# A decoder layer on eight cores: memory-token RMSNorm and transpose moved into the phase-1 pipeline through a DRAM scratch

**Trace summary.** The page is one execution under the profiler, slowest core; times in us unless marked ns, Lnnn a source line. Parts: engine busy times, 40 slices in busy tenths (PEclk is TensorE's granted clock), DMA queues, the critical chain, the costliest instruction groups (busy, mean ns, idle before and its releaser), DMA issues.

```text
span 2198.5 us, 38407 instructions; the slowest of 8 cores (2183.9 to 2198.5 us)
## 1 busy us (share of the span) xinstructions
PE 1803.1 (82%) x13316; PEld 1039.7 (47%) x13460; DVE 1006.1 (46%) x1430; ACT 781.2 (36%) x1232; POOL 184.4 (8%) x189
## 2 busy tenths in 40 slices
PE   3589999999999999999839989834388867788886
PEld 1244444445455444444315438612166656566532
DVE  2112233323333333322001999064388878888433
ACT  3112333323323333222000112221278866788411
POOL 3000000000000000000001111000023200122000
PEclk9789999999999999999969999976599988999998
DMA  9923144433344443411175675533232295230233
GB/s 231 183 49 114 40 144 144 141 84 105 123 136 133 144 144 112 148 58 39 39 145 63 73 115 68 77 81 58 68 103 88 90 188 139 88 83 13 74 119 134
DMA packets 133753, 229.70 MB, mean 104 GB/s; under 512 B 51904, under 2 KB 99648, under 8 KB 119360
## 3 DMA queue, kind: packets, MB, share of 16 engines
q1 hardware_dynamic: 59984, 153.14, 22.2%
q0 software_dynamic: 73584, 74.09, 19.6%
HBM read 216.11 MB, written 51.51 MB: 122 GB/s over the span
## 4 chain that ended last, share of the span: by engine, by line
PE 65%; DMA 12%; DVE 8%; ACT 7%; issue 6%; another core or an unknown queue 1%; POOL 1%; SPq 0%; DVEq 0%; ACTq 0%; POOLq 0%
PE pmm L353 20%; PE pmm L331 19%; PE pmm L453 7%; PE pacc L775 6%; ACT pTb L748 4%; PE pmm L464 3%; PE pS L715 3%; PE pT L245 2%; DMA wb<-w_in 2%; DMA wk<-w_in 2%; DMA xo<-x_own 2%; DMA hTo<-hscr 1%; DMA gh<-gscr 1%; DVE xo L852 1%; DVE yfox L789 1%
## 5 line engine op out<-in xcount | busy, mean ns | idle before, releaser
L331 PE MATMUL pmm<-hT,wk 128*128 128x512 bf16 x2000 | 449.4, 384 | 55.6 <-DMA wk<-w_in 27.4
L353 PE MATMUL pmm<-wv,hT 128*128 128x512 bf16 x1984 | 449.2, 382 | 18.9 <-DMA wv<-w_in 15.4
L748 ACT ACTIVATE pTb<-Sb 128x512 bf16<-128x512 f32 x576 | 348.1, 629 | 54.5 <-DVE Sb L735 19.7
L331 PEld LDWEIGHTS pmm<-hT,wk 128*128 128x128 bf16 x2048 | 200.7, 99 | 296.5 <-issue 67.7
L353 PEld LDWEIGHTS pmm<-wv,hT 128*128 128x128 bf16 x2048 | 199.2, 98 | 250.1 <-issue 23.1
L775 PE MATMUL pacc<-Vh,pTb 128*128 128x129 bf16 x2304 | 237.6, 227 | 69.2 <-ACT pTb L748 55.5
L745 DVE TENSOR_TENSOR Sb<-pS,biasall 128x512 f32<-128x512 f32 x448 | 277.4, 682 | 0.5
L715 PE MATMUL pS<-qh,KT 128*128 128x128 bf16 x2304 | 232.8, 226 | 18.4 <-DMA KT<-kscr 18.4
L362 DVE CAST vst<-pmm 128x512 bf16<-128x512 f32 x64 | 44.4, 693 | 379.2 <-PE pmm L353 357.0
L453 PE MATMUL pmm<-hTo,wb 128*128 128x512 bf16 x751 | 171.3, 386 | 50.1 <-DMA hTo<-hscr 42.2
L775 PEld LDWEIGHTS pacc<-Vh,pTb 128*128 128x128 bf16 x2304 | 150.7, 100 | 126.2 <-issue 93.3
(11 more groups left out here) (127 smaller groups left out, 1222.2 us busy)
## 6 DMA issues: line engine op xcount, KB each, us to landing
xb<-x_all SPq DMA_DIRECT2D x64, 1024.0 KB, 11.3
wb<-w_in POOLq DMA_DIRECT2D x36, 512.0 KB, 5.8
vscr<-vst POOLq DMA_DIRECT2D x16, 1032.0 KB, 7.1
Vh<-vscr SPq DMA_DIRECT2D x16, 1032.0 KB, 6.3
kscr<-kst POOLq DMA_DIRECT2D x16, 1024.0 KB, 5.1
KT<-kscr SPq DMA_DIRECT2D x32, 512.0 KB, 4.7
xb<-x_own SPq DMA_DIRECT2D x8, 1024.0 KB, 14.5
xo<-x_own SPq DMA_DIRECT2D x8, 1024.0 KB, 6.8
```

The costliest lines, as they stand in the source:

```text
L331: sc.op(P, lambda e, k=k, hh=hh, pm=pm, hT=hT: e.matmul(out=pm[:], lhsT=wk[:, k, hh * 128:(hh + 1) * 128], rhs=hT[:, k, :], start=(k == 0) ...
L353: sc.op(P, lambda e, k=k, i=i, cg=cg, pm=pm, hT=hT: e.matmul(out=pm[:], lhsT=hT[:, k, i * 128:(i + 1) * 128], rhs=wv[:, k, cg * 512:(cg + ...
L748: sc.op(A, lambda e: e.activation(out=pTb[p4][:], in_=Sb[s3][:], func=AF.Exp), reads=[r_Sb[s3]], writes=[r_pTb[p4]])
```

**Old kernel.**

| what | value |
|---|---|
| device time, median of 2 executions (lowest to highest) | 2324.42 us (2202.67 to 2446.16) |
| the profiled execution, device time | 2200.0 us |
| its span on the slowest core (eight cores: 2183.9 to 2198.5) | 2198.5 us |
| TensorE busy | 1803.1 us, 82% |
| VectorE busy | 1006.1 us, 46% |
| ScalarE busy | 781.2 us, 36% |
| chain that ended last: TensorE, DMA, VectorE, ScalarE | 65%, 12%, 8%, 7% |

**Computes.**

```python
h = rmsnorm(x, norm_g[l])                      # x (1, 8192, 2048) f32
proj = h @ w_in[l]
(cv_a, cv_b, cv_gate, fq, fk, fv, f_logit, fox_gate, mq, mem_gate) = jnp.split(proj, SPLITS, axis=-1)
...                                            # conv group -> y_conv, forgetting attention -> y_fox
mkv = rmsnorm(mem, mem_norm_g[l]) @ w_mem_kv[l]     # mem (1, 256, 2048): the part that is moved is rmsnorm(mem, ...)
mk, mv = jnp.split(mkv, 2, axis=-1)
y_mem = memory_attention(mq.reshape(B, S, N_MEM_HEADS, HEAD_DIM), mk.reshape(mshp), mv.reshape(mshp))
y_mem = y_mem * jax.nn.silu(mem_gate)
y = jnp.concatenate([y_conv, y_fox, y_mem], axis=-1)
x = x + y @ w_out[l]                           # then a final rmsnorm
```

**Modification.** The two memory tiles are normalised and transposed in chunks 13 and 14 of phase 1, in the place that the own tiles have in chunks 3 to 12, and stored to a new DRAM scratch hmscr. The gains mem_norm_g (128 x 2048 f32, 1 MB) are loaded at the start of phase 1, on SyncE's queue ahead of the first x tiles, and no longer in the memory stage. The memory stage reads hmT from hmscr in one transfer of 1 MB. One of the two K staging buffers of phase 1 is given up.

```diff
+    hmscr = nc.dram_tensor("hmscr", [128, 16, 256], BF16, kind="Internal").ap()
...
-            ksts = [(sb(p1, [128, H, 512], BF16, "kst"), R()) for _ in range(2)]
+            ksts = [(sb(p1, [128, H, 512], BF16, "kst"), R()) for _ in range(1)]
...
+            mg_rep1 = sb(p1, [128, D], F32, "mgrep1"); r_mg1 = R()
+            sc.dma(SY, "c3", mg_rep1[:], mg_rep_d, writes=[r_mg1])
+            r_hmscr = [R(), R()]
+
+            def rms_mem(mt):
+                t = tcn["t"]
+                tcn["t"] += 1
+                slot_of[("mem", mt)] = t
+                hb, r_hb = hbs[t % 4]
+                rmsnorm_tile(xbs[t % NXB], mem[mt * 128:(mt + 1) * 128, :], mg_rep1, r_mg1, hb[:], r_hb, "xb%d" % (t % NXB))
+
+            def tr_mem(mt):
+                t = slot_of[("mem", mt)]
+                hb, r_hb = hbs[t % 4]
+                hso, r_hso = hsos[mt % 2]
+                transpose_tile(hb, r_hb, pT, r_pT, lambda k0, k1, hso=hso: hso[:, k0:k1, :], r_hso, A if (t % 2 == 0) else V)
+                sc.dma(SY, "hso%d" % (mt % 2), hmscr[:, :, mt * 128:(mt + 1) * 128], hso[:], reads=[r_hso], writes=[r_hmscr[mt]])
...
-                kst, r_kst = ksts[g % 2]
+                kst, r_kst = ksts[0]
...
+                    if nchunks == 16 and 13 <= g < 15:
+                        if hh == 0:
+                            rms_mem(g - 13)
+                        if hh == 2:
+                            tr_mem(g - 13)
...
-                sc.dma(G, "kst%d" % (g % 2), kscr[:, :, g * 512:(g + 1) * 512].rearrange("h d t -> d h t"), kst[:],
+                sc.dma(G, "kst0", kscr[:, :, g * 512:(g + 1) * 512].rearrange("h d t -> d h t"), kst[:],
...
-                    mg_rep = sb(mb, [128, D], F32, "mgrep"); r_mg = R()
...
-                    xbs = [(sb(mb, [128, D], F32, "xb"), R(), sb(mb, [128, 4], F32, "ss"), R()) for _ in range(2)]
-                    hbs = [(sb(mb, [128, D], BF16, "hb"), R()) for _ in range(2)]
...
-                    sc.dma(SY, "c3", mg_rep[:], mg_rep_d, writes=[r_mg])
...
-                    for t in range(2):
-                        hb, r_hb = hbs[t]
-                        rmsnorm_tile(xbs[t], mem[t * 128:(t + 1) * 128, :], mg_rep, r_mg, hb[:], r_hb, "mxb%d" % t)
-                        transpose_tile(hb, r_hb, pT, r_pT, lambda k0, k1, t=t: hmT[:, k0:k1, t * 128:(t + 1) * 128], r_hmT, A if t == 0 else V)
+                    sc.dma(SY, "hmT", hmT[:], hmscr, reads=r_hmscr, writes=[r_hmT])
```

More of the change, by code:

```diff
@@ L380, in build_nc @@
                 sc.dma(G, "dbg", dbg[:, 0:8192], hTs[lg][0][:].rearrange("p k t -> p (k t)"), reads=[hTs[lg][1]])
-                sc.dma(G, "dbg", dbg[:, 8192:12288], ksts[lg][0][:].rearrange("p h t -> p (h t)"), reads=[ksts[lg][1]])
                 sc.dma(G, "dbg", dbg[:, 16384:16384 + 512], zcol[:].rearrange("p t h -> p (t h)"), reads=[r_zcol])
```

**After the run.** Faster: a run takes 0.54% less time than it did.

| | before | changed |
|---|---|---|
| device time, median (lowest to highest) | 2205.04 us (2201.69 to 2446.16), 10 executions | 2194.00 us (2190.25 to 2416.64), 11 executions |
| ratio, 95% interval | | 0.9946 [0.9936, 0.9957] |
| the profiled execution, device time | 2200.00 us | 2194.29 us |
| span of its slowest core | 2198.5 us (core 4) | 2192.7 us (core 5) |
| TensorE busy | 1803.1 us | 1813.8 us |

The highest times are executions in which a die was clocked lower; the ratios, and the medians and means of executions named further down, leave them out. The change makes the kernel 0.54% faster, about 12 us.

The account below looks back on a forecast made before the run. Three places, each bound differently: the memory stage by its chain, then w_mem_kv's loads; phase 1 by TensorE; the start by transfers. 13.2 - 3 - 4.2 = 6 us off the profiled 2200.0 us gives 2194 us, range 2182 to 2212 us.

Parts of the forecast that it names:

- The memory stage, 13.2 us saved: Between conv branch and memory attention: memory tiles leave the chain, so the projections start at about 1499 us, not 1512.2.
- The first half: First of the two w_mem_kv loads in the memory stage: estimated at 19.5 us with 1.25 MB of other loads beside it.
- the end of VectorE's bias chain: Memory stage: VectorE's forget-gate bias work was expected to end at 1498 us, close to the landing of w_mem_kv.
- The start, 4.2 us lost: Ahead of the first x tiles: reading 1 MB of memory gains at 249 GB/s delays all that follows by 4.2 us.
- The two tiles in phase 1, 3 us lost: TensorE-bound pipelined phase: each added memory tile lengthens its chunk by at most 1.6 us, about 3 us together.
- The single K buffer, nothing: K staging in phase 1: one buffer has some 30 us, a whole V half, to be stored, and should cost nothing.
- The other side, 2208 us: Strongest opposing case: gains delay x, wk and wv by some 10 us, late weights save only 5 us, tiles cost 3.

**Why the prediction was right in the time, and too small in the gain.**

The main cause of the measured gain: the memory projections start 32.5 us behind the first activation of the memory stage, and no longer 48.0 us. Two things left that stage together. The RMSNorm and the transposes of two tiles left the chain behind the bias table; and 3 MB of loads (gains and memory tokens) gave way to one of 1 MB, so that w_mem_kv, which the projections wait for next, landed 32.1 us behind the first activation and no longer 38.4. By these landings 9.1 us of the stage's 15.5 are the tiles and 6.4 us the loads, an estimate, since no run took the tiles out with exactly the old loads kept. That the loads count is shown: with those 3 MB put back beside the new one, read by nothing, the weights landed at 42.1 us, the projections started at 42.6 us and the kernel took 0.9996 [0.9985, 1.0007] of the time before.

The forecast was 2194 us, and 2194.0 us was measured. That it came out to the microsecond is luck: two errors in it cancel. It took off 6 us from a profiled execution of 2200.0 us; that execution was some 4 us quicker than the median of its job, 2204.3 us, and the change brought 0.54%, about 12 us, on the slowest core (7 to 11 us in the mean of the cores).

Point by point, the terms of the sum, measured as means of the eight cores and of two traces of each kernel:

- *The memory stage, 13.2 us saved.* The mechanism was right: the tiles leave, w_mem_kv is the next limit, and it depends on what is loaded beside it. The size was 15.5 us (48.0 to 32.5). The first half was estimated at 19.5 us and took 17.5, the second at 15.3 and took 14.7. Both estimates rest on the slowest core before, which had the longest of the eight loads (26.3 and 15.3 us; the means were 24.1 and 14.6). The forecast set the end of VectorE's bias chain beside it, as if the start waited for that too; it does not: the projections don't read the table, and they start at 32.5 us while the table is finished at 33.9. The trace's own releaser, a piece of that table which ended at the same moment, would have misled; with the load 10 us later the trace named the load.
- *Behind the projections, nothing in the sum.* The stretch from the projections to the first attention matmul fell by 2.2 us, from 77.4 to 75.2 us (by 1.0 and 3.4 us in the two pairs of traces). 1.3 us of it is a table load of ScalarE: the tiles' square root stood between the forget gate's exponential and the attention's, and each change between the two functions cost a load. This is the term that the prediction left out. ScalarE's table loads in the memory stage, first before, then after (count, busy us, mean ns, idle time ahead):

```profile
L599 ACT ACT_TABLE_LOAD x1 | 1.3, 1283 | 10.4 <-DVE ycT L564 10.4
L233 ACT ACT_TABLE_LOAD x1 | 1.3, 1283 | 0.1
L651 ACT ACT_TABLE_LOAD x1 | 1.3, 1283 | 3.1 <-PE pS L648 3.1
```

```profile
L618 ACT ACT_TABLE_LOAD x1 | 1.3, 1283 | 10.5 <-DVE ycT L587 10.5
```

  The load in front of the memory attention's first exponential is gone, and the time from the start of the last projection matmul to that exponential fell from 2.0 to 0.7 us on the mean of the cores, in both traces of either kernel. The Trainium skill, page "ScalarE: Activation LUTs", section "What ACT_TABLE_LOAD costs", gives 1283 ns for the load and another 1380 ns for a drain; the trace agrees on the 1283 ns, and here only the 1.3 us left the chain.
- *The start, 4.2 us lost.* Right in mechanism and size: the first V matmul came at 109.92 us against 105.97, 4.0 us later (5.1 and 2.9 us in the two pairs). With the gains loaded in chunk 10 it was back at 105.5 us and the mean of the cores' spans fell by 4.5 us; in that job this kernel took 0.9917 [0.9896, 0.9938] of the time before.
- *The two tiles in phase 1, 3 us lost.* Right for their own two chunks: on the slowest core 63.44 and 63.13 us against 61.88, together 2.8 us. Phase 1 as a whole, from its first to its last V matmul, grew by 4.4 us (979.3 to 983.7); without the tiles it lasted 980.7 us. What the forecast lacked is the chunk behind them: TensorE stood still for 1.64 us ahead of chunk 15 where it had been 1.29, and on eight of the sixteen cores in the two traces the granted clock fell to its lower level there (0.54 of full speed over 3.7 us on core 5), so that 16 matmuls took 5.1 us in place of 3.45. That makes chunk 15 0.8 us longer in the mean. The other 0.7 us lie in chunks that no edit touched and stay open.
- *The single K buffer, nothing.* Right: in both traces of the changed kernel, on every core, each store of the buffer had landed at least 25.0 us before the next chunk wrote to it.
- *The other side, 2208 us:* a start later by 10 us and weights that still land late, so that the stage saves only 5 us. Neither came; but with 3 MB of loads put back the stage saved just 5.5 us and nothing was left of the gain, so the second half of it was a live risk.

The sum with the measured sizes: 15.5 + 2.2 - 4.0 - 4.4 = 9.3 us, and 1.2 us in the two remaining stretches, 10.5 us in all as the mean of the cores. The sum that was forecast, 6 us, lacked the 2.2 us behind the projections, which was no term of it, and 2.3 us of the memory stage; the rest are differences of about 1 us either way, which is less than two traces of one kernel differ in some of these stretches.

The Trainium skill, page "DMA: Bandwidth & Descriptors", section "Issuing engines are not separate DMA queues", says that transfers started by different engines run on the same DMA engines and interleave. The traces agree, and give a size: half of w_mem_kv, 4 MB issued by GpSimd, took 14.6 us alone, 17.5 us beside 1.25 MB issued by SyncE, 24.1 us beside 3.25 MB and 27.7 us beside 4.25 MB (means of the cores), between 2 and 4 us for each MB.

**What to carry to other kernels.**

When work is moved out of a stage, look for the next thing that the stage waits for, and for what its transfers share their way with: here some 6 of the stage's 15 us came from loads that left together with the work, and with those loads left behind, beside the new one, the same change gains nothing. A constant that is needed late should not be loaded ahead of the first inputs: 1 MB there cost 4 us, and moving it brought them back. And before a gain of half a per cent is summed up, take more than one execution as the base, and all cores in place of the slowest: the profiled execution was 4 us quicker than the median, and the mean of the cores put the gain at 7 us in one job and 10.6 us in another.

**What the runs showed of the hardware.**

- A releaser that the trace names can be a coincidence: a bias instruction that the projections don't read ended 0.4 us ahead of them, while the load that they needed had landed at 1509.9 us, 0.5 us ahead. Landing times tell such cases apart.
- ScalarE loaded a table (1283 ns) each time when the work changed between exponential and square root; moving the square roots away also took the load out that stood ahead of the memory attention, whose own instructions no edit touched.
- A tile worked in between the matmuls of a chunk can cost in the next one: TensorE's pause ahead of chunk 15 grew from 1.29 to 1.64 us on most cores, and on eight of sixteen cores its granted clock then fell for the first group of matmuls (5.1 us in place of 3.45); on the other eight, after as long a pause, it did not, and no run tells what decides between them.
